# Products of two-chunk blocks spread over all four 64x64 quarters of the PE array, odd heads' halves exchanged

**Trace summary.** One profiled execution on the slowest core, in us unless ns is written; L12 is line 12 of the kernel. 1 busy time (PEld: TensorE's weight loads), 2 busy tenths in 40 slices (PEclk: granted clock), 3 DMA queues, 4 the chain that ended last, 5 costly groups with the idle time before them and its releaser, 6 DMA issues.

```text
span 446.0 us, 9795 instructions; the slowest of 8 cores (427.3 to 446.0 us)
## 1 busy us (share of the span) xinstructions
PE 395.8 (89%) x4234; PEld 318.9 (72%) x4234; DVE 268.5 (60%) x402; ACT 199.0 (45%) x276; POOL 102.2 (23%) x39
## 2 busy tenths in 40 slices
PE   2799999989899799889877989899888989999993
PEld 1688746878677589878876968787535877777772
DVE  3794665997588575565257334662255575767662
ACT  4872667884251141122111121542283766776621
POOL 1000000000002040000000000000087488989880
PEclk9899999988999889999969795999989999999998
DMA  7962001101241596683627581055515999999701
GB/s 205 337 242 94 1 2 47 48 0 47 49 108 12 98 261 109 121 258 73 115 75 198 86 240 25 3 192 191 187 49 198 326 325 348 335 345 344 323 0 48
DMA packets 62730, 67.65 MB, mean 152 GB/s; under 512 B 51936, under 2 KB 52320, under 8 KB 61280
## 3 DMA queue, kind: packets, MB, share of 16 engines
q1 hardware_dynamic: 62688, 67.04, 50.1%
HBM read 61.15 MB, written 5.78 MB: 150 GB/s over the span
## 4 chain that ended last, share of the span: by engine, by line
PE 62%; DVE 12%; DMA 11%; issue 5%; ACT 4%; SPq 3%; POOL 2%; POOLq 0%; DVEq 0%; ACTq 0%
PE bank L1869 16%; PE bank L328 15%; PE bank L1092 10%; DMA f_raw<-in_w_down 3%; PE bank L1069 3%; PE bank L1315 3%; DMA inv_scratch<-LM 3%; DMA xin<-in_x_t 2%; PE bank L340 2%; DMA n_scratch<-N 1%; PE bank L1189 1%; PE bank L1178 1%; DMA LA<-n_scratch 1%; PE bank L1151 1%; PE bank L923 1%
## 5 line engine op out<-in xcount | busy, mean ns | idle before, releaser
L895 POOL TENSOR_TENSOR f_lo<-f_raw,f_hi 128x1024 fp32r<-128x1024 f32 (+2 forms) x17 | 88.2, 5186 | 16.6 <-ACT f_hi L887 16.3
L328 PE MATMUL bank<-hhi,w_hi 128*128 128x512 f32 x144 | 63.4, 440 | 11.0 <-DVE hlo L687 11.0
L895 DVE TENSOR_TENSOR f_lo<-f_raw,f_hi 128x3072 fp32r<-128x3072 f32 (+2 forms) x17 | 55.7, 3287 | 25.9 <-ACT f_hi L887 25.8
L887 ACT ACTIVATE f_hi<-f_raw 128x4096 fp32r<-128x4096 f32 (+1 forms) x17 | 59.8, 3526 | 23.7 <-DMA f_raw<-in_w_gu 14.2
L328 PE MATMUL bank<-hhi,w_lo 128*128 128x512 f32 x144 | 59.0, 410 | 0.0
L328 PE MATMUL bank<-hlo,w_hi 128*128 128x512 f32 x144 | 58.8, 409 | 0.0
L328 PEld LDWEIGHTS bank<-hhi,w_hi 128*128 128x128 f32 x144 | 29.0, 202 | 23.0 <-DVE hlo L687 11.4
L1869 PE MATMUL bank<-f_hi,h2hi 128*128 128x512 f32 x88 | 35.2, 400 | 4.7 <-issue 2.8
L1543 POOL TENSOR_SCALAR sm<-sm 128x8 f32<-128x8 f32 x1 | 0.2, 197 | 158.6 <-DVE sm L1852 158.6
L1869 PE MATMUL bank<-f_hi,h2lo 128*128 128x512 f32 x88 | 34.4, 391 | 0.0
L1869 PE MATMUL bank<-f_lo,h2hi 128*128 128x512 f32 x88 | 34.3, 390 | 0.0
(11 more groups left out here) (226 smaller groups left out, 762.0 us busy)
## 6 DMA issues: line engine op xcount, KB each, us to landing
f_raw<-in_w_gu SPq DMA_DIRECT2D x11, 2048.0 KB, 15.7
f_raw<-in_w_down SPq DMA_DIRECT2D x5, 2048.0 KB, 15.4
w_own<-in_w_in SPq DMA_DIRECT2D x11, 512.0 KB, 7.7
xin<-in_x_t SPq DMA_DIRECT2D x8, 512.0 KB, 11.4
wo<-in_w_out SPq DMA_DIRECT2D x2, 2048.0 KB, 12.2
w_raw<-in_w_in SPq DMA_DIRECT2D x7, 512.0 KB, 3.7
inv_scratch<-zeros SPq DMA_DIRECT2D x4, 512.0 KB, 13.4
n_scratch<-N SPq DMA_DIRECT2D x16, 128.0 KB, 3.0
```

What stands on the lines that cost most here:

```text
L328: mm = pe.matmul(o, w[s][:, k, :], x[:, q, k, :], start=k == 0 and n == 0, stop=k == KD - 1 and n == 2)
L887: act.activation(fhi[f % len(fhi)][:, 0:n], fraw[i][:, 0:n], ACT.Copy).then_inc(s_fhi, 1)
L895: eng.tensor_tensor(flo[i][:, c], fraw[i][:, c], fhi[f % len(fhi)][:, c].bitcast(F32), ALU.subtract).then_inc(signal, 1)
```

**Starting point.**

| what | value |
|---|---|
| time, median of 3 runs (lowest, highest) | 448.96 us (448.15, 453.69) |
| profiled execution's own time | 447.75 us |
| span of its slowest core (core 2) | 446.0 us |
| spans of the 8 cores | 427.3 to 446.0 us |
| granted TensorE clock, mean of a core | 0.946 (core 2) to 0.981 (core 1) |
| busy in the span: PE, PEld, DVE, ACT, POOL | 89%, 72%, 60%, 45%, 23% |
| chain that ended last: PE, DVE, DMA, issue | 62%, 12%, 11%, 5% |
| of it: line 1092, the block products | 10% |

**Computes.**

```python
def step(S, inp):                       # per token, per head, S is 64 x 64
    r_t, w_t, k_t, v_t, kk_t, a_t = inp
    sa = jnp.einsum('bhvk,bhk->bhv', S, -kk_t)
    S = (S * w_t[:, :, None, :] + sa[..., None] * (kk_t * a_t)[:, :, None, :]
         + v_t[..., None] * k_t[:, :, None, :])
    return S, jnp.einsum('bhvk,bhk->bhv', S, r_t)
```

**Patch.** An odd head's sub-chunk is kept in the other half of the partitions for N, Q, G, M, the keys `kt` and what is recalled. The products for Q, G and M (and Hq, Om of the core's own tokens) so take turns on all four 64x64 quarters of the array, while the substitutions and the recall and carry products stay on two. A product's result now lies in two PSUM banks, which are claimed as a pair (0 with 1, 3 with 4, in turn, for all six products); both token transposes share bank 2. Pictures of N and loads of XT are split into four DMAs each in place of two, the copy of `kt` into four ScalarE instructions in place of one, and the order of some work around the products is changed (AHEAD 7; `against`, `tokens` and `fill` moved).

```diff
-AHEAD = 6
+AHEAD = 7
...
+        low = root.enter_context(nc.psum_tensor("banks01", [P, 2, HALF], F32))
+        two = root.enter_context(nc.psum_tensor("bank2", [P, HALF], F32))
+        high_ = root.enter_context(nc.psum_tensor("banks34", [P, 2, HALF], F32))
+        bank = [low[:, 0, :], low[:, 1, :], two, high_[:, 0, :], high_[:, 1, :],
+                *(root.enter_context(nc.psum_tensor(f"bank{b}", [P, HALF], F32)) for b in range(5, 8))]
+        PAIR = {8: (low, (0, 1)), 9: (high_, (3, 4))}
...
             def claim(self, pe, job, b):
+                for previous in sorted({self.last[i] for i in (PAIR[b][1] if b in PAIR else (b,))} - {None}):
+                    pe.wait_ge(free[previous[0]], previous[1] + 1)
                 self.of[job] = b, self.n[b]
-                if self.n[b]:
-                    pe.wait_ge(free[b], self.n[b])
+                for i in (PAIR[b][1] if b in PAIR else (b,)):
+                    self.last[i] = self.of[job]
                 self.n[b] += 1
-                return bank[b]
+                return PAIR[b][0] if b in PAIR else bank[b]
...
-                    o = bank[(b0, b1)[e]][rows(j), p * P:(p + 1) * P].rearrange("p (x n) -> p x n", x=2)
+                    o = bank[(b0, b1)[e]][rows(j ^ e), p * P:(p + 1) * P].rearrange("p (x n) -> p x n", x=2)
...
-            def solve_bank():
-
-                places.append(4 - len(places) % 2)
+            def solve_pair():
+
+                places.append(8 + len(places) % 2)
                 return places[-1]
 
-            def quads(job, lhs, rhs):
-
-                b = B.claim(pe, job, solve_bank())
+            def straight(job, lhs, rhs):
+
+                b = B.claim(pe, job, solve_pair())
                 for h in range(H):
                     for r in halves:
-                        mm = pe.matmul(b[r, h * HD:(h + 1) * HD], lhs[r, h, :], rhs[r, h, :], start=h == 0, stop=h == H - 1,
+                        mm = pe.matmul(b[r, 0, h * HD:(h + 1) * HD], lhs[r, h, :], rhs(r, h), start=h == 0, stop=h == H - 1,
                                        skip_group_check=True)
                 B.done(mm, job)
 
+            def crossed(job, lhs, rhs):
+
+                b = B.claim(pe, job, solve_pair())
+                for p in range(NP):
+                    for e in range(2):
+                        for r in range(2):
+                            mm = pe.matmul(b[rows(r ^ e), r, p * HD:(p + 1) * HD], lhs[rows(r), 2 * p + e, :], rhs(r, p, e),
+                                           start=p == 0, stop=p == NP - 1, skip_group_check=True)
+                B.done(mm, job)
+
+            class coupled:
+
+                def __init__(self, u):
+                    self.u = u
+
+                def __getitem__(self, at):
+                    r, h, _ = at
+                    return Q[self.u % 2][r, (0 if r.start == 0 else 1) ^ (h % 2), h // 2, :]
+
             def coupling(u):
-                pe.wait_ge(s_xt[u % 2], 32 * (u // 2) + 32)
+                pe.wait_ge(s_xt[u % 2], 64 * (u // 2) + 64)
                 pe.wait_ge(s_n, 2 * u + 2)
-                quads(("Q", u), XT[u % 2], N[u])
+                crossed(("Q", u), XT[u % 2], lambda r, p, e: N[u][rows(r), 2 * p + e, :])
 
             def substitution(u, k):
                 if k == 0:
@@ -1104,49 +1130,48 @@
                     B.emptied(pe, ("bt", u))
                 else:
                     B.emptied(pe, ("h", k - 1, u))
-                quads(("h", k, u), Q[u % 2], g[u % 2][(k - 1) % 2] if k else bt[u % 2])
+                x = g[u % 2][(k - 1) % 2] if k else bt[u % 2]
+                straight(("h", k, u), coupled(u), lambda r, h: x[r, h, :])
 
             def solved(u):
                 pe.wait_ge(s_xl[u % 2], 32 * (u // 2) + 32)
                 B.emptied(pe, ("h", 2, u))
-                quads(("G", u), X[u % 2], g[u % 2][0])
+                crossed(("G", u), X[u % 2], lambda r, p, e: g[u % 2][0][rows(r), 2 * p + e, :])
 
             def through_keys(u):
                 B.emptied(pe, ("G", u))
                 for e in range(2):
                     B.emptied(pe, ("nk", e, u))
-                quads(("M", u), K[u], G[u % 2])
+                crossed(("M", u), K[u], lambda r, p, e: G[u % 2][rows(r), r ^ e, p, :])
...
-                b = B.claim(pe, (kind, u), 2 if kind == "kt" else 1)
+                b = B.claim(pe, (kind, u), 2)
...
-                        mm = pe.matmul(bank[5 + j][rows(e), o:o + HD], M[rows(j), h, :], vtok[rows(j), t, h * HD:(h + 1) * HD],
+                        mm = pe.matmul(bank[5 + j][rows(e), o:o + HD], M[rows(j), j ^ e, p, :], vtok[rows(j), t, h * HD:(h + 1) * HD],
...
-                        mm = pe.matmul(bank[5 + e][rows(j), p * HD:(p + 1) * HD], kkn[rows(e), t, p, rows(j)], S[rows(e), p, :],
+                        mm = pe.matmul(bank[5 + e][rows(j ^ e), p * HD:(p + 1) * HD], kkn[rows(e), t, p, rows(j)], S[rows(e), p, :],
...
-                        mm = pe.matmul(bank[5 + j][rows(e), o:o + HD], G[t % 2][rows(j), h, :], R[rows(j), h, :], start=False, stop=False,
-                                       skip_group_check=True)
+                        mm = pe.matmul(bank[5 + j][rows(e), o:o + HD], G[t % 2][rows(j ^ e), j, p, :], R[rows(j ^ e), h, :],
+                                       start=False, stop=False, skip_group_check=True)
...
                 solved(b)
                 if b == LAST:
                     own_solved()
+                fill(t, 2)
                 if t + AHEAD < NT:
                     against(pe, t + AHEAD, 0, 1)
                 elif t == OWN_STEPS:
                     own_against()
-                fill(t, 2)
                 carry(t, 1)
                 if a < NT:
                     substitution(a, 1)
                 if a == LAST:
                     own_substitution(1)
-                fill(t, 3)
+                if t + 3 < NT:
+                    tokens("bt", t + 3)
                 through_keys(b)
                 if b == LAST:
                     own_through_keys()
+                fill(t, 3)
+                fill(t, 4)
                 if a < NT:
                     tokens("kt", a)
-                if t + 3 < NT:
-                    tokens("bt", t + 3)
-                fill(t, 4)
                 fill(t, 5)
...
-                for j in range(2):
-                    sp.dma_start(bass.AP(d_n.tensor, (t % 2) * 64 * IMG + j * 4 * IMG, [[SUB, SUB], [8 * IMG, H], [1, SUB]]),
-                                 N[t][rows(j), :, :]).then_inc(s_img, 16)
+                for q in range(2):
+                    for e in range(2):
+                        first = (t % 2) * 64 * IMG + e * 8 * IMG + (q ^ e) * 4 * IMG
+                        sp.dma_start(bass.AP(d_n.tensor, first, [[SUB, SUB], [16 * IMG, NP], [1, SUB]]), N[t][rows(q), e::2, :]
+                                     ).then_inc(s_img, 16)
...
+            def crossed(t):
+
+                sp.wait_ge(s_img2, 16 * (t // 2) + 16)
+                step = SUB * 2 * P + SUB
+                for q in range(2):
+                    for e in range(2):
+                        at_ = (t % 2) * 64 * IMG2 + e * 8 * IMG2 + (q ^ e) * step
+                        sp.dma_start(XT[t % 2][rows(q), e::2, :], bass.AP(d_i.tensor, at_, [[2 * P, SUB], [16 * IMG2, NP], [1, SUB]])
+                                     ).then_inc(s_xt[t % 2], 16)
...
+            def keep_crossed(job, dst):
+                b = B.result(act, job)
+                B.read(act.activation(dst, b[:, :, 0:4 * HD].rearrange("p s (a n) -> p s a n", a=NP), ACT.Copy), job)
+
+            def keep_keys(u):
+                b = B.result(act, ("kt", u))[:, :].rearrange("p (a e n) -> p a e n", a=NP, e=2)
+                for q in range(2):
+                    for e in range(2):
+                        ins = act.activation(kt[rows(q), q ^ e, :, :], b[rows(q), :, e, :], ACT.Copy).then_inc(s_ktq, 1)
+                act.wait_ge(s_ktq, 4 * u + 4)
+                act.sem_inc(free[2], 1)
```

More of the change, by code:

```diff
@@ L110, in hybrid_block @@
     with root:
-        bank = [root.enter_context(nc.psum_tensor(f"bank{b}", [P, HALF], F32)) for b in range(8)]
-        full = [sem(f"bank_full{b}") for b in range(8)]
-        free = [sem(f"bank_free{b}") for b in range(8)]
+        low = root.enter_context(nc.psum_tensor("banks01", [P, 2, HALF], F32))
[4 more added lines that the diff above has]
+        PAIR = {8: (low, (0, 1)), 9: (high_, (3, 4))}
+        full = [sem(f"bank_full{b}") for b in range(8)] + [sem("pair01_full"), sem("pair34_full")]
+        free = [sem(f"bank_free{b}") for b in range(8)] + [sem("pair01_free"), sem("pair34_free")]
         class Banks:
             def __init__(self):
-                self.of, self.n = {}, [0] * 8
+                self.of, self.n, self.last = {}, [0] * 10, [None] * 8
             def claim(self, pe, job, b):
+                for previous in sorted({self.last[i] for i in (PAIR[b][1] if b in PAIR else (b,))} - {None}):
```

(106 more changed lines are left out.)

26 lines of the change are left out of this document (14 added, 12 removed).

**After the run.** Slower: a run takes 2.0% more time than it did.

| | before | changed |
|---|---|---|
| time, median (lowest, highest) | 448.9 us (448.15, 453.69) | 457.34 us (455.63, 458.96) |
| ratio, 95% interval | | 1.0204 [1.0155, 1.0253] |
| profiled execution's own time | 447.75 us | 457.18 us |
| spans of the 8 cores | 427.3 to 446.0 us | 440.4 to 455.4 us |

The change made the kernel 2% slower.

A forecast was written before the change was run, and what follows sets the result against it. TensorE's record issue was taken to bind stage 2 most of the time: 449 - 13 (closer spacing) + 4 (saving not reaching the time) + 1 (DMAs, copies, pairs) = 441 us, between 433 and 450.

The forecast's parts named there:

- closer spacing saves 0.5 us for each of 26 products: Q, G, M, Hq and Om products: records 16 ns apart, not 32, over 32 records; 13 us if all on the path.
- TensorE binds stage 2, so two thirds of the saving end up in the time: Stage 2: TensorE binds most of the time; a third, some 4 us, is lost to waits and low clock.
- split DMAs, added copies and pairs cost 1 us at most: Split DMAs, three added ScalarE copies per step and paired banks cost little where those engines are idle: 1 us at most.
- the new order is worth about nothing: Changed order of work around the products: about nothing in the time.
- The clock: Gaps on slowest core drop 10 us stretches to 0.66, about 3 us each, up to 459 us; slower by over 2%: 0.05.

The follow-up runs named there:

- the kernel with the swapped loop and no DMA added ahead of the chain: Changed kernel without added DMAs ahead of the blocks' load, Q, G, M loops reordered to all even heads, then odd: 449.03 us against 449.9, ratio 0.9977.

**Why the prediction was wrong.**

The prediction was 441 us (433 to 450), a gain of 13 us from closer records less 5 us of costs; the changed kernel took 457.34 us against 448.9.

**The main cause.** The change splits the pictures of N and the loads of XT into four DMAs for each step in place of two, and one queue issues them one after another; the XT loads at 0.65 to 0.70 us each (2.61 us for four, 5.60 us for eight). They stand ahead of the load of the 16x16 blocks, from which the inverses of the next two steps are made. That load went out 9.2 us later on one core (191.87 us against 182.65), VectorE's inverses and the state behind them followed late, and TensorE waited. With nothing but these DMAs split, the kernel before took 458.03 us against 447.93 on the same chip (ratio 1.0244). With the DRAM layout turned so that no DMA is added ahead of that load, the changed kernel took 447.91 against 449.9 (ratio 0.9936). In the first comparison a low clock in the last stage added to it, some 4 us in the profiled execution (below).

**The step "closer spacing saves 0.5 us for each of 26 products": right as a size.** A product's 32 records take 0.69 us in place of 1.15, so 0.46 us is saved, 12 us in all for 26 products. TensorE was busy 10 us less between 160 and 310 us on core 2, and 6 us less in the kernel with no DMA added ahead of the load of the blocks.

**The step "TensorE binds stage 2, so two thirds of the saving end up in the time": wrong, and not only because of the delay.** I read a busy share of about 90% as a bound. With no DMA added ahead of the load of the blocks, the whole rest of the change gained 0.1 to 1.2%, some 3 us, where 8 were forecast. In that kernel, using two quarters at a time gave back 0.28 us of each product, 7.3 us of TensorE's time in all, and moved the time by about 1.8 us, with intervals that overlap. In the changed kernel, using two quarters at a time moved nothing that can be seen (ratio to the kernel before 1.0176 against 1.0184, each uncertain by about 1%). What took up the saved time is seen in part: on core 2 TensorE was idle for 21.6 us between 160 and 310 us in the kernel with no DMA added ahead of that load, against 15.5 before; its longest waits there were for XT (4.0 us), for a bank of stage 1 (4.0) and for the state (2.7). The exact worth of the spacing stays open, since two quarters at a time undid only part of it and the noise is as large as the effect.

**The step "split DMAs, added copies and pairs cost 1 us at most": the term that was mis-sized.** I priced them by how idle the engines are. The split DMAs alone cost 10 us, while the kernel that keeps the copies and the pairs and adds no DMA ahead of the load of the blocks lost nothing. The prices were in the trace of before: its queue took 2.61 us for the four XT loads and 4.14 us for the four pictures, directly ahead of the load that VectorE then waited 2.22 us for. Eight added DMAs between two loads of the blocks are 5.2 us at the 0.65 us of an XT load, in a chain that repeats; with the DMAs split alone, the load on core 2 fell behind by 5.4 us in one round and 4.2 in the next.

**The step "the new order is worth about nothing": wrong, in its favour.** With the order of before put back and all else changed, the kernel took 467.85 us, some 13 us more than the changed kernel on the same chip by their ratios (1.0477 and 1.0184), and TensorE's token transposes waited 13.6 us in all on one core for the bank that both kinds now share.

**The pairs.** On core 2 of the changed kernel the second Q product, now directly behind the first, waited 4.1 us for VectorE to empty a bank of stage 1. Most of that wait is not new: the kernel before had 2.0 to 2.9 us of it on cores 0, 1 and 3, and none on core 2. The kernel with no DMA added ahead of the load of the blocks has 4.0 us of it on core 2 and is not slower, so it is not the cause of the loss. What the paired banks alone cost was not tried.

**The clock** was named as the way to a slower kernel, by gaps in stage 2. There it hardly moved: 0.90 against 0.92 between 160 and 310 us on core 2. It had a part in the first comparison by another way. In the first profile of the changed kernel all cores ran most of the last stage at 0.81 to 0.83 of full speed, between the two levels of 1.2 and 2.4 GHz, and of the 9.4 us by which the slowest core's span grew, 3.8 lie within that stage. Repeated elsewhere, the kernel had 1.00 there and was slower than the kernel before by 1.8% [0.6, 3.0] all the same. So the low clock is no condition of the loss; why it came is open.

The Trainium skill, page "Perfetto Trace Analysis", section "What 'DMA-bound' means", counts among the bounds of a DMA-bound kernel the DMA sequencer: the issuing engine's track is solid with DMA slices, and that time is descriptor generation, not data moving. The trace agrees on the solid track: in the changed kernel the queue's slices run from 178.06 us over 5.60 us to 183.66 and go on at 183.76 for 6.54 us more, where the same bytes took 2.61 and 4.14 us before. What the queue does within a slice no run here shows.

**What to carry to other kernels.**

Count DMAs on a serial queue before splitting them: halving these loads left the issue time of each as it was, and what matters is the first transfer behind them that somebody waits for. A chain that goes through DRAM and back once per step adds up such costs, and an engine that is 90% busy beside it may still be following it; look for what its longest waits end on before pricing a faster product. Where a new layout splits transfers, see whether the layout in DRAM can be turned so that the split falls on the tensor that is needed last. And compare the granted clocks of two profiles stage by stage before all of a difference is put down to a change.

**What the runs showed of the hardware.**

- Issue time on the queue went by the number of DMAs and not by their bytes: XT at 128 KB each took 2.61 us for four, at 64 KB each 5.60 us for eight. For the pictures of N it was 4.14 us for four, and 6.54 and 5.80 us for eight at half the size.
- Records of 64x64 products follow each other every 30 to 32 ns on two quarters (32 records in 1.15 us) and every 15 to 16 ns on four (0.69 us). Two quarters first and then the other two give 0.97 us for 32 records, closer to the middle than to the 1.15 us that I expected; why is open.
- A granted clock of 0.81 to 0.83 held on all 8 cores from about 355 to 420 us in one profile, with 0.26 us from one 128x512 matmul to the next in place of 0.23, and was absent from a repeat of the same kernel. It came once more, on cores 6 and 7 alone, in the profile of the kernel with the swapped loop and no DMA added ahead of the chain; cores 4 and 5 of the same die had 1.00 there. The Trainium skill, page "TensorE: Matmul & The Clock Gate", section "Part 1: The HAM clock gate", describes a current limiter that takes a whole die to a third level of 13/16, 81.2%, once a third core of it runs dense matmuls. The level agrees with these traces. The rest does not: the kernel before and the repeat ran the same matmuls on all 8 cores at 1.00, and the second time only two cores of a die were at 0.81.
